# A hybrid decoder layer on eight cores: value chunks and gates in another order, one half-load moved

**Profile.** How to read it: one execution, slowest core, us unless ns; L and a number is a source line. 1 busy time by engine, 2 the same in 40 slices (tenths; PEclk the granted TensorE clock), 3 DMA queues, 4 the chain that set the end, 5 groups by cost and what they waited for, 6 DMA issues and landing times.

```text
span 334.7 us, 5002 instructions; the slowest of 8 cores (330.5 to 334.7 us)
## 1 busy us (share of the span) xinstructions
PE 317.5 (95%) x1775; PEld 242.1 (72%) x1775; DVE 238.4 (71%) x452; ACT 208.4 (62%) x369; POOL 31.4 (9%) x69
## 2 busy tenths in 40 slices
PE   8699979999999999999999999999999999999880
PEld 6378369899888689999995776995456556765630
DVE  2535758664678756567669978866498899959884
ACT  3665365646663445445549593665799999867742
POOL 3005910010010202302100000000000000000000
PEclk9799997999999999999999999999999999999997
DMA  6999772441643382149696999999999999999911
GB/s 132 306 302 342 232 251 65 127 127 23 228 127 125 92 284 71 61 122 301 204 275 226 279 329 320 309 302 244 286 340 312 339 337 330 304 325 326 337 48 31
DMA packets 21653, 76.31 MB, mean 228 GB/s; under 512 B 2427, under 2 KB 2555, under 8 KB 21629
## 3 DMA queue, kind: packets, MB, share of 16 engines
q1 hardware_dynamic: 21549, 75.73, 71.8%
q0 software_dynamic: 80, 0.26, 0.4%
HBM read 75.72 MB, written 0.26 MB: 227 GB/s over the span
## 4 chain that ended last, share of the span: by engine, by line
PE 71%; DMA 14%; ACT 6%; DVE 5%; issue 2%; SPq 1%; ACTq 0%; DVEq 0%
PE bank L1504 18%; PE bank L1505 17%; PE bank L1506 17%; DMA more<-stream 12%; PE bank L1537 6%; ACT w_h L526 3%; DMA raw<-stream 3%; PE bank L1548 2%; DVE w_l L532 2%; PE bank L1803 2%; PE bank L1804 1%; PE bank L1611 1%; PE bank L1612 1%; PE bank L1872 1%; ACT g_c L1026 1%
## 5 line engine op out<-in xcount | busy, mean ns | idle before, releaser
L532 DVE TENSOR_TENSOR w_l<-raw,w_h 128x1024 fp32r<-128x1024 f32 x55 | 66.1, 1221 | 16.3 <-ACT w_h L526 15.8
L526 ACT ACTIVATE w_h<-raw 128x1024 fp32r<-128x1024 f32 x55 | 56.3, 1050 | 4.8 <-DMA raw<-stream 2.8
L532 DVE TENSOR_TENSOR w_l<-more,w_h 128x1024 fp32r<-128x1024 f32 x40 | 47.8, 1220 | 11.8 <-ACT w_h L526 11.8
L526 ACT ACTIVATE w_h<-more 128x1024 fp32r<-128x1024 f32 x40 | 41.1, 1053 | 5.7 <-DMA more<-stream 4.9
L1504 PE MATMUL bank<-w_h,x_l 128*128 128x256 f32 x128 | 37.8, 295 | 2.1 <-DVE w_l L532 2.1
L1505 PE MATMUL bank<-w_l,x_h 128*128 128x256 f32 x128 | 36.8, 288 | 0.0
L1506 PE MATMUL bank<-w_h,x_h 128*128 128x256 f32 x128 | 36.7, 287 | 0.0
L1504 PE MATMUL bank<-w_h,a_l 128*66 128x512 f32 x72 | 33.3, 463 | 0.2 <-DVE a_l L1316 0.2
L1505 PE MATMUL bank<-w_l,a_h 128*66 128x512 f32 x72 | 28.3, 393 | 0.0
L1506 PE MATMUL bank<-w_h,a_h 128*66 128x512 f32 x72 | 28.3, 393 | 0.0
L1504 PEld LDWEIGHTS bank<-w_h,x_l 128*128 128x128 f32 x128 | 25.0, 196 | 3.3 <-DVE w_l L532 2.3
(11 more groups left out here) (233 smaller groups left out, 714.4 us busy)
## 6 DMA issues: line engine op xcount, KB each, us to landing
raw<-stream SPq DMA_DIRECT2D x77, 512.0 KB, 8.6
more<-stream SPq DMA_DIRECT2D x50, 512.0 KB, 10.3
more_m<-stream SPq DMA_DIRECT2D x12, 512.0 KB, 12.8
raw<-stream SPq DMA_DIRECT2D x6, 256.0 KB, 6.9
cst<-consts SPq DMA_DIRECT2D x1, 364.5 KB, 10.2
h<-own SPq DMA_DIRECT2D x1, 264.0 KB
xot<-own_t SPq DMA_DIRECT2D x1, 264.0 KB, 9.8
k_s<-g_final POOLq DMA_DIRECT2D x1, 256.0 KB, 5.7
```

The source lines that it names most:

```text
L526: nc.scalar.activation(cut_slot(c)[0], entry(r), ACT.Copy).then_inc(rounded, 1)
L532: nc.vector.tensor_tensor(o_l, entry(r), o_h.bitcast(F32), ALU.subtract).then_inc(split, 1)
```

**Timings so far.**

| what | before |
|---|---|
| median of 3 runs | 335.51 us (335.13 to 335.8) |
| the profiled execution: its time, span of its slowest core | 336.44 us, 334.7 us |
| spans of the 8 cores | 330.5 to 334.7 us |
| granted TensorE clock, mean of a core | 0.983 to 0.994 |
| busy: TensorE, VectorE, ScalarE | 317.5, 238.4, 208.4 us |
| TensorE busy in 8 to 18, 40 to 50, 50 to 60, 60 to 160 us | 7.06, 7.74, 10.00, 100.00 us |
| granted clock in 8 to 18, 40 to 50, 50 to 60, 60 to 70 us | 0.83, 1.00, 0.83, 1.00 |
| start of the norm row's transposes (L1548) | 32.85 us |
| second value unit, third value unit, first scores: start | 51.70, 55.95, 58.92 us |
| chain that ended last, by share of the span | TensorE 71%, DMA 14%, ScalarE 6%, VectorE 5% |

**Reference program.**

```python
def hybrid_mixer(a, w_in, b_forget, g_fox, g_moba, w_out):   # a = rmsnorm(h, g_mix)
    proj = a @ w_in
    q_f, k_f, v_f, f_logit, q_m, k_m, v_m = jnp.split(proj, cuts, axis=-1)
    log_f = jax.nn.log_sigmoid(f_logit + b_forget).transpose(0, 2, 1)
    o_f = fox_attention(to_heads(q_f, 8), to_heads(k_f, 8), to_heads(v_f, 8), log_f)
    ...
def fox_attention(q, k, v, log_f):
    c = jnp.cumsum(log_f, axis=-1)
    ...
    s = jnp.einsum('bhqd,bhkd->bhqk', qb, k) * scale
    s = s + cb[..., :, None] - c[..., None, :]
    ...
def reference(...):
    h = h + hybrid_mixer(rmsnorm(h, g_mix), ...)
    h = h + memory_cross_attention(rmsnorm(h, g_cross), rmsnorm(mem, g_mem), ...)
    h = h + conv_glu_ffn(rmsnorm(h, g_ffn), ...)
    return rmsnorm(h, g_final)
```

**Patch.** In the first group, C0 moves behind the cut of both value chunks, C1 behind the scaling of q, and C2 is divided: the subtraction and the scan stay in C2, which moves behind the first value unit, and the split of the sum becomes a step C3 behind QT. The keys' low parts KL0 and KL1 are taken before the chunk of K3 is cut, and KL2 between the two value chunks. At the start the second half of the first weight (entry 1, part 1) is loaded after both halves of the second pair of x tiles, and is rounded and cut after the fourth x tile; the buffers of the first three entries are given back after all three are cut.

```diff
-SPLITS[0] = SPLITS[1]
+SPLITS[0] = SPLITS[1] = SPLITS[2]
 ROUNDS = SPLITS
-X_PIECE = [1, 3] + [SPLITS[RPOS[("xT", k // 2)]] - 1 + k % 2 for k in range(2, KT)]
-W0_PIECE = [2, 4]
+X_PIECE = [1, 3, 4, 5] + [SPLITS[RPOS[("xT", k // 2)]] - 1 + k % 2 for k in range(4, KT)]
+W0_PIECE = [2, 6]
...
-            ew.extend([("RX",), ("C0",), ("K", 0, 0), ("K", 0, 1)])
+            ew.extend([("RX",), ("K", 0, 0), ("K", 0, 1), ("KL", 0, 0), ("KL", 0, 1)])
             cut_chunk(kq_chunk("K", 0, 3))
-            ew.extend([("KL", 0, 0), ("KL", 0, 1), ("K", 0, 2), ("KL", 0, 2)])
+            ew.append(("K", 0, 2))
             cut_chunk(W_IN - 4)
-            ew.append(("C1",))
+            ew.append(("KL", 0, 2))
             cut_chunk(W_IN - 3)
-            ew.append(("QS", 0))
+            ew.extend([("C0",), ("QS", 0), ("C1",)])
             unit(("K", 0, 3))
-            ew.append(("C2",))
...
         unit(("V", g, 0, 0))
+        if g == 0:
+            ew.append(("C2",))
         unit(("QT", g))
+        if g == 0:
+            ew.append(("C3",))
...
-                    if r == 0:
-                        for n in range(2):
-                            part_ = slice(512 * n, 512 * (n + 1))
-                            for e in (0, 1):
-                                sp.dma_start(entry(e)[:, part_], stream[e][:, part_])\
-                                  .then_inc(landed[SLOT[e]] if n else half_landed[e], 16)
-                    elif r == 2:
-                        sp.dma_start(entry(r)[:, 0:512], stream[r][:, 0:512]).then_inc(half_landed[r], 16)
-                        sp.dma_start(entry(r)[:, 512:CH], stream[r][:, 512:CH]).then_inc(landed[SLOT[r]], 16)
+                    for e, n in ((0, 0), (1, 0), (0, 1), (2, 0), (2, 1), (1, 1)) if r == 0 else ():
+                        part_ = slice(512 * n, 512 * (n + 1))
+                        sp.dma_start(entry(e)[:, part_], stream[e][:, part_])\
+                          .then_inc(landed[SLOT[e]] if n else half_landed[e], 16)
...
-                    if i == 0:
-                        round_w0(j)
+                    if k in (0, 3):
+                        round_w0(k // 3)
...
-                elif kind == "C2":
+                elif kind == "C3":
                     act.wait_ge(f_dve, 5)
                     act.wait_ge(zeroed, 6)
                     nc.scalar.activation(c_hl[0:NH, :], fz[3], ACT.Copy).then_inc(c_hi, 1)
...
-                    if i == 0:
-                        cut_w0(j)
+                    if k in (0, 3):
+                        cut_w0(k // 3)
...
                     nc.vector.tensor_tensor_scan(fz[3], ones_row, fz[2], 0.0, ALU.mult, ALU.add).then_inc(f_dve, 1)
+                elif kind == "C3":
                     dve.wait_ge(c_hi, 1)
```

**After the run.** New time over old: 0.9926, so faster.

| what | before | after |
|---|---|---|
| median of 7 runs | 335.51 us (334.84 to 336.36) | 333.23 us (331.52 to 333.89) |
| ratio, 95% interval | | 0.9926 (0.9902 to 0.995) |
| span of the slowest core in the profiled execution | 334.7 us | 331.0 us |
| spans of the 8 cores there | 330.5 to 334.7 us | 326.5 to 331.0 us |
| granted clock, mean of a core | 0.983 to 0.994 | 0.985 to 0.995 |

The change made the kernel 2.3 us faster; 4.6 us were forecast. The slowest core is core 2 after, and was core 0 before.

What follows compares the result with a forecast made beforehand. The prediction took TensorE as the bound up to the first scores, with three gaps set by loads or the vector engines. It summed 2.1 + 1.3 + 1.2 = 4.6 us, from 335.5 to 331.0 us, range 329.4 to 333.8.

Steps and rivals of the forecast that it cites:

- a wait of TensorE for the second value chunk: First value unit: with both value chunks cut before the gates, TensorE's stall for the second chunk's low part goes, 2.1 us.
- the half pace of the matmuls behind that wait: Second value unit: it took 4.25 us where the third took 2.97; without the stall full pace was expected, 1.3 us.
- the 1.2 us at the norm row: Start: x tiles 2 and 3 come one half-load sooner, shrinking the 1.80 us wait at 13.23; about 1.2 us usable.
- The shift at the first scores: Behind the first scores: few gaps until past 160 us, weights released by own progress, so an early shift arrives nearly whole.
- cut near 42.4 us: Second value chunk, new order with old durations: cut near 42.4 us, before TensorE asks for it near 46.
- The gates' sum was called tight: Low part of the cumulative gates: ready near 53 us, TensorE asks near 53.6; a little was taken off.
- The rival in which they would wait 4 us more than the old stall did: Second value chunk late, gates queue, first scores wait, second half-pace stretch: about 336.6 us; chance of slower 0.06.

**Why the prediction was right on the direction and had twice the gain.**

**The main cause of the gain is the order of ScalarE's and VectorE's work.** With that part alone the kernel took 329.76 us where the kernel before took 333.42, a ratio of 0.9882 (0.986 to 0.9904), 3.9 us. From the norm row's transposes to the first scores the mean core took 26.51 us before and 22.33 us with the order alone. The forecast gave this part 3.4 us: 2.1 for a wait of TensorE for the second value chunk, which ScalarE rounded only behind the gates, and 1.3 for the half pace of the matmuls behind that wait.

**That 3.4 came near 3.9 is in part luck.** The forecast took TensorE as the bound up to the first scores. The traces show that the list of ScalarE's and VectorE's work was: in the kernel before the first scores started 3.54 or 3.55 us behind VectorE's split of the gates' sum on all eight cores, whatever TensorE had stood before, because the low part of the first value unit sat behind that split, and the third value unit waited for it. The half pace (a granted clock of 0.50 in 52 to 54 us) showed on cores 0, 2 and 4 alone; on cores 1, 3, 5, 6 and 7 the third value unit stood 1.50 us instead. Full pace alone would have met the same wait, so the 1.3 us had no ground of their own. With the order alone the split ended 0.3 us ahead of the first scores on the mean core, so of the 4.3 us between the start of the spread and the first scores 3.2 lie behind the split: the change puts the low part ahead of the gates' scan and split. The other 1.1 us lies between the spread and the end of the split (24.2 us before, 23.1 with the order alone); there VectorE had stood 2.94 us on every core for the second chunk, which came behind the gates, and with the order alone this wait is gone. This is read from one execution of each kernel; no run parts the moves of the list from one another.

**The step that failed is the 1.2 us at the norm row.** The forecast was that x tiles loaded half a load sooner would let the norm row's transposes start 1.2 us sooner, up to the end of a chain "that the change leaves alone". (The transposes of core 0 are given at 32.85 us there; the trace has them at 32.69.) Two things were wrong. First, the core that was read, the slowest, was one of three on which TensorE came last; on the other five TensorE was already waiting for that chain, 1.4 to 2.7 us, so reaching the place sooner could give nothing there. One of those five, core 4, ended at 333.9 us where the slowest ended at 334.7, so in that execution the whole part could have given 0.8 us at most. Second, the part brought a loss. With the moved half-load and its later give-back of the first three buffers, and the old order, the kernel took 334.63 us against 333.42, ratio 1.0031 (1.0009 to 1.0053): 1.0 us lost instead of 1.2 gained. With 3.9 us from the order that makes 2.9, and the change measured 2.5 us by its ratio on one chip (0.9926) and 3.1 us on the other (0.9908). The two parts add up, so nothing else is needed to explain the missing half.

**That the norm row bounds this place** is what shortening its chain shows: with two of the three Newton rounds of the norm's inverse root left out, TensorE's wait fell from 1.61 to 0.08 us on the mean core, and the kernel took 329.33 us, where the change took 331.63 on the same chip; by the ratios to the kernel before (0.9873 against 0.9908 and 0.9926) that is 1.2 to 1.8 us, though the intervals of the first two overlap.

**How the moved half-load loses stays open.** Giving each of the three buffers back as soon as its own data was cut, with the half-load still moved, brought 329.26 us (0.9877), all that the part had cost, and the queue's share in 12 to 16 us went from 0.87 back to 1.00. The late give-back without the moved half-load also emptied the queue (0.88), but cost nothing that can be seen (0.9875). So by these ratios the loss needs both; the interval of the repeated change (0.9878 to 0.9937) overlaps those of the two, that of its first measurement (0.9902 to 0.995) at most touches them. A later norm row alone does not explain it: on the second chip the spread started at 29.79 us on the mean core with the order alone, and at 30.5 to 30.9 in the four kernels with all or some of the moved part and the chain as it was, in the two that lost nothing as well. What the traces suggest, and no run here isolates, is that TensorE, finished sooner and held up by the norm row, stands longer, and that the clock then falls to 0.50 for some 3 us on some cores. In the two profiled executions of the change that happened on one and three of eight cores; with the order alone on none; with the early give-back, and with the late give-back and the old half-loads, on one. Such a core of the change took 23.4 to 23.96 us from the transposes to the first scores, the others 21.9 to 22.8, and the metric takes the slowest core. In the kernel before the clock fell there on three cores too, and cost nothing: the list held them at 26.4 us either way; with the moved part and the old order one of two such cores took 27.64. Single executions carry these counts, so they stay a suggestion.

**What held.** The shift at the first scores reaches the end: from there to the last matmuls the mean core took 262.36 us before and 262.21 after. The second value chunk was forecast to be cut near 42.4 us; on core 2 its rounding ran until 43.9, and the low part until 46.0 us, and TensorE did not wait for it. The gates' sum was called tight, and it was: on six of the eight cores the first scores started 0.10 us behind the end of its split, with a wait of at most 0.37 us ahead of them. The rival in which they would wait 4 us more than the old stall did not come. The measured 333.23 us lies in the range of 329.4 to 333.8, near its upper end, and it lies there because a part that was to win lost.

The gates' cost on ScalarE was priced from the trace: the logarithm's table load is 1.28 us in both kernels. The Trainium skill, page "ScalarE: Activation LUTs", section "What ACT_TABLE_LOAD costs", gives about 1283 ns for the load and another 1380 ns for a drain with it. The first figure agrees with this trace; of a drain the trace shows nothing, since the logarithm starts 1.29 us behind the start of the load (50.02 against 48.73). By the page, as an estimate, the gates of the kernel before would have held the second value chunk 1.4 us longer than they did.

**What to carry to other kernels.**

Before a wait is priced, read it on all cores: a limit that the slowest core does not show (here a wait of 1.7 us for a norm row) can be the floor of the others, and an engine that gets there sooner only waits longer. Where two engines walk one list in order, a stretch whose length is the same whatever stalls the third engine shows (26.4 us here) is set by that list; order it by who waits for what. And when a transfer is moved, ask when its buffer comes free: one line that joined three releases took the queue's share from 1.0 to 0.9. Alone that cost no time here; beside the moved half-load, undoing it brought the kernel from a ratio of 0.9908 or 0.9926 to 0.9877.

**What the runs showed that I had not expected.**

The cores load the same stream and yet start the spread of the norm row at 29.97 to 32.86 us in one execution of the kernel before; the spans of the cores differ by 4 us, and the time is that of the worst. The clock also falls unevenly: with each buffer given back early one core stood 2.48 us ahead of the transposes and kept a granted clock of 1.00 (2.4 GHz), another stood 1.43 us and had 0.50 (1.2 GHz) from 33 to 36 us.
